# A hybrid decoder layer: the first stage without a barrier, x on its own queue, the modulation's weights in quarters

### Which function is being tuned?

```python
def mixer_layer(x, c, ...):                        # D_MODEL = 1024, 8 heads of 128
    mod = jax.nn.silu(c) @ ada_w + ada_b           # ada_w: 1024 x 3072
    shift, scale, gate = jnp.split(mod, 3, axis=-1)
    h = rmsnorm(x, norm_pre) * (1.0 + scale[:, None]) + shift[:, None]
    proj = h @ w_in                                # 1024 x 10256
    hA, cA, bA, zA, qkv, zB, beta_raw, alpha_raw, gA, gB = jnp.split(proj, offs, axis=-1)
    a_conv, new_buf_a = causal_dwconv(cA * hA, buf_a, conv_a_w)
    yA = ((bA * a_conv) * jax.nn.silu(zA)) @ w_out_a
    ...                                            # branch B: conv, gated delta rule, norm, gate
    merged = jax.nn.sigmoid(gA) * yA + jax.nn.sigmoid(gB) * yB
    y = x + gate[:, None] * rmsnorm(merged @ w_o, norm_post)
```

### Which lines change?

The first stage's instructions move into functions and run at the head of the second block, with no barrier between. SyncE issues the first four x tiles ahead of `vecs`, and the other x tiles ahead of the small tables, and no longer waits for the pieces of `ada_w`. Each piece of `ada_w` is loaded in four parts. The tiles `wA`, formerly loaded behind the barrier, are issued behind `ada_w`, ahead of `w_head`, and the masks before the barrier's former place. x tiles 4 to 7 move to another part of the arena, the turns 8 to 15 use four banks instead of six, and the planner is told when tokens and weights arrive.

```diff
@@ head_order
-                    first = f_tokens(nb) if u == 1 else [("F", 0, "lh1")] if u == 2 else []
+                    first = f_tokens(nb) if u == 1 else [("F", 0, "lh1")] if u == 2 else [("F", nb, "in")] if u == 0 else []
+                    if u == 0:
+                        first.append(("F", 0, "wh"))
...
     def f_squares():
+        for nb in range(2):
+            yield st("dma", ("F", nb, "in"), 0.5 + 3.2 * nb)
+        for j, us in ((0, 0.5), (1, 2.0), (3, 3.5), (2, 5.0)):
+            yield st("dma", ("F", j, "wA"), us)
+        yield st("dma", ("F", 0, "wh"), 9.0)
...
     def turn_bank(n):
-            return B[n % ROT] if n < 16 else B[2 + n % 4]
+            return B[n % ROT] if n < 8 else B[2 + n % 4]
@@ SyncE
-                sp.dma_start(out=vecs[:], in_=vecs_d).then_inc(s_vecs, 16)
-                sp.dma_start(out=hvb[:], in_=hvb_d).then_inc(s_hv, 16)
-                sp.dma_start(out=tri, in_=tri_d).then_inc(s_tri, 16)
-                sp.dma_start(out=sels, in_=sels_d).then_inc(s_tri, 16)
-                for g in range(4):
-                    sp.wait_ge(s_ada[g], 16)
-                    for i in ((0, 1), (2, 3), (4, 5), (6, 7, 8, 9, 10, 11, 12, 13, 14, 15, 16))[g]:
-                        sp.dma_start(out=fx[i] if i < 16 else fx[i][0:NS, :], in_=xp[i * 128:(i + 1) * 128, :] if i < 16 else xsm).then_inc(s_x[i], 16)
+            for i in range(4):
+                sp.dma_start(out=fx[i], in_=xp[i * 128:(i + 1) * 128, :]).then_inc(s_x[i], 16)
+            sp.dma_start(out=vecs[:], in_=vecs_d).then_inc(s_vecs, 16)
+            for i in range(4, NT):
+                if i == 16:
+                    sp.wait_ge(p_ct, 1)
+                sp.dma_start(out=fx[i] if i < 16 else fx[i][0:NS, :], in_=xp[i * 128:(i + 1) * 128, :] if i < 16 else xsm).then_inc(s_x[i], 16)
+            sp.dma_start(out=hvb[:], in_=hvb_d).then_inc(s_hv, 16)
+            sp.dma_start(out=tri, in_=tri_d).then_inc(s_tri, 16)
+            sp.dma_start(out=sels, in_=sels_d).then_inc(s_tri, 16)
@@ GpSimd
-                for i in range(4):
-                    g.dma_start(out=ada[i], in_=wt3(ada_w[i])).then_inc(s_ada[i], 16)
+            for i in range(4):
+                for k in range(0, 8, 2):
+                    g.dma_start(out=ada[i][:, k:k + 2, :], in_=wt3(ada_w[i])[:, k:k + 2, :]).then_inc(s_ada[i], 16)
...
+            for j in (0, 1, 3, 2):
+                g.dma_start(out=wA[:, j], in_=wt3(w_bra[0, j])).then_inc(s_wA[j], 16)
             g.dma_start(out=wts[0][:], in_=wt3(w_head[0])).then_inc(s_w[0], 16)
             g.dma_start(out=wab, in_=wt3(w_ab)).then_inc(s_wg, 16)
+            g.dma_start(out=maskb[:], in_=maskb_d).then_inc(s_mk, 16)
...
@@ TensorE: modulate, and the projections in the second block
-                    pe.wait_ge(s_ada[g], 16)
+                pe.wait_ge(s_ada[g], 64)
...
-                            if u == 1 and j == JS[0]:
-                                tokens_ready(pe, 2 + nb)
+                            if u < 2 and j == JS[0]:
+                                tokens_ready(pe, 2 * u + nb)
...
-                            if v == 1 and j == 0:
-                                tokens_ready(pe, 2 + nb)
+                            if v < 2 and j == 0:
+                                tokens_ready(pe, 2 * v + nb)
@@ the blocks
-        with nc.Block() as block:
             @block.sync
             def _(sp):
+                first_sync(sp)
...
```

More of the change, by code:

```diff
@@ L339, in branch_a @@
                             load = [k(f"w{j}")]
-                        yield st("pe", k(f"pa{j}", nb), 0.9, *load, *(f_tokens(nb) if v == 1 else []), reader=k(ev, nb))
+                        yield st("pe", k(f"pa{j}", nb), 0.9, *load, *(f_tokens(nb) if v == 1 else [("F", nb, "in"), ("F", j, "wA")] if v == 0 else []), reader=k(ev, nb))
                         yield st("pe", k(f"pb{j}", nb), 0.9, k(f"pa{j}", nb))
@@ L391, in f_rates @@
     def f_rates():
-        yield st("dma", ("F", 0, "wab"), 4.0)
+        yield st("dma", ("F", 0, "wab"), 10.0)
         for q, (i0, i1) in enumerate(RATES):
@@ L840, in build_nc @@
         p_f = count("p_f", "m0 m1"); a_f = count("a_f", "sq0 sq1 sqrt"); d_f = count("d_f", "ss eps rec y0 y1 add")
-        fx = [arena_t[:, i * D:(i + 1) * D] for i in range(8)] + [arena_t[:, ring_off + 2048 + i * D:ring_off + 2048 + (i + 1) * D] for i in range(4)]
+        fx = [arena_t[:, (zr0_off if i >= 4 else 0) + i % 4 * D:(zr0_off if i >= 4 else 0) + (i % 4 + 1) * D] for i in range(8)] + [arena_t[:, ring_off + 2048 + i * D:ring_off + 2048 + (i + 1) * D] for i in range(4)]
         fx += [wts[1][:].rearrange("p k n -> p (k n)").bitcast(F32)[:, i * D:(i + 1) * D] for i in range(2)]
@@ L847, in build_nc @@
         ada += [wts[1][:], arena_t[:, ring_off + 4096:ring_off + 6144].bitcast(BF16).rearrange("p (k n) -> p k n", k=8)]
-        c17 = arena_t[:, zr0_off:zr0_off + D]
+        c17 = fx[16]
         fjunk = [ot.bitcast(BF16), rso.bitcast(BF16)]
@@ L942, in evict_dve, with first_sync @@
                               op0=ALU.mult, op1=ALU.add).then_inc(d_ev, 1)
+        def first_sync(sp):
+            sp.dma_start(out=c17[0:1, :], in_=cp_d).then_inc(s_c, 16)
+            sp.dma_start(out=c17[1:17, :], in_=cs).then_inc(s_c, 16)
+            sp.dma_start(out=ident[:], in_=ident_d).then_inc(s_id, 16)
+            for i in range(4):
[8 more added lines that the diff above has]
+            sp.dma_start(out=sels, in_=sels_d).then_inc(s_tri, 16)
@@ new lines, in first_gpsimd @@
+        def first_gpsimd(g):
+            for i in range(4):
+                for k in range(0, 8, 2):
+                    g.dma_start(out=ada[i][:, k:k + 2, :], in_=wt3(ada_w[i])[:, k:k + 2, :]).then_inc(s_ada[i], 16)
+            g.memset(ones_f[:], 1.0).then_inc(g_ones, 1)
+            g.memset(ones_b[:], 1.0).then_inc(g_ones, 1)
+            g.memset(mean_b[:], 1.0 / 128).then_inc(g_ones, 1)
+            g.memset(epsc[:, 0:1], EPS).then_inc(g_ones, 1)
+            g.memset(epsc[:, 1:2], 128 * EPS * EPS).then_inc(g_ones, 1)
+            g.memset(epsc[:, 2:3], 128 * EPS).then_inc(g_ones, 1)
+            g.memset(ssx[:, 16:17], 1.0).then_inc(g_ones, 1)
+            for j in (0, 1, 3, 2):
+                g.dma_start(out=wA[:, j], in_=wt3(w_bra[0, j])).then_inc(s_wA[j], 16)
+            g.dma_start(out=wts[0][:], in_=wt3(w_head[0])).then_inc(s_w[0], 16)
+            g.dma_start(out=wab, in_=wt3(w_ab)).then_inc(s_wg, 16)
+            g.dma_start(out=maskb[:], in_=maskb_d).then_inc(s_mk, 16)
+            g.dma_start(out=sel24[:], in_=sel24_d).then_inc(s_mk, 16)
+            g.dma_start(out=mkb[:].rearrange("p t l n -> p (t l n)"), in_=mks_d).then_inc(s_mk, 16)
+            for i in (3, 7):
+                scale_x(g, i, i // 2)
@@ new lines, in first_scalar, with first_tensor, modulate @@
+        def first_scalar(act, tables):
+            act.wait_ge(s_c, 32)
+            tables.need("silu")
+            act.activation(out=c17[0:17, :], in_=c17[0:17, :], func=AF.Silu).then_inc(a_silu, 1)
+            for p in range(4):
+                square(act, 2 * p)
+                square(act, 2 * p + 1)
+                root(act, tables, p, 2 * p, 2 * p + 2)
+            act.wait_ge(d_mod.sem, d_mod.at(0, "ap"))
+            for n in range(0, 16, 2):
+                evict_act(act, n)
+        def first_tensor(pe):
+            def modulate(g):
+                pe.wait_ge(s_ada[g], 64)
+                if g >= 2:
+                    pe.wait_ge(d_mod.sem, d_mod.at(0, f"m{g - 2}"))
+                for j in range(4):
+                    for k in range(8):
+                        ins = pe.matmul(out=B[6 + g % 2][:, j * 17:(j + 1) * 17], lhsT=ada[g][:, k, j * 128:(j + 1) * 128], rhs=sc17[:, k, :],
+                                        start=(k == 0), stop=(k == 7))
+                ins.then_inc(p_mod, 1)
+            pe.wait_ge(s_id, 16)
+            pe.wait_ge(a_silu, 1)
+            for k in range(8):
+                ins = pe.transpose(out=B[6][:, k * 17:(k + 1) * 17], in_=c17[0:17, k * 128:(k + 1) * 128], identity=ident[0:17, 0:17])
+            ins.then_inc(p_ct, 1)
+            pe.wait_ge(d_ct, 1)
+            for g in range(3):
+                modulate(g)
+            for n in range(16):
+                if n == ROT:
+                    modulate(3)
+                if n % 8 == 0:
+                    for i in range(n // 2, n // 2 + 4):
+                        xh_ready(pe, i)
+                if n >= ROT:
+                    evicted(pe, n - ROT if n < 12 else n - 4)
+                turn(pe, n)
@@ new lines, in first_vector, with modulated @@
+        def first_vector(dve):
+            def modulated(g):
+                dve.wait_ge(p_mod, g + 1)
+                if g == 0:
+                    dve.wait_ge(s_vecs, 16)
+                d_mod.up(dve.tensor_tensor(out=modfm[:, 4 * g:4 * g + 4, :], in0=B[6 + g % 2][:, 0:68].rearrange("p (j n) -> p j n", j=4),
```

(58 more changed lines are left out.)

### Where does the old version spend its time?

The page is one execution under the profiler, slowest core; times in us unless marked ns, Lnnn a source line. Parts: engine busy times, 40 slices in busy tenths (PEclk is TensorE's granted clock), DMA queues, the critical chain, the costliest instruction groups (busy, mean ns, idle before and its releaser), DMA issues.

```text
span 1207.8 us, 28848 instructions; the slowest of 8 cores (1195.5 to 1207.8 us)
## 1 busy us (share of the span) xinstructions
PE 1060.1 (88%) x8864; PEld 566.2 (47%) x8864; DVE 757.9 (63%) x1379; ACT 715.5 (59%) x1552; POOL 464.1 (38%) x744
## 2 busy tenths in 40 slices
PE   1259999999999999999999998898789689999996
PEld 1235445555555555555555554454434434444442
DVE  0135787898998888779778888787524123332335
ACT  0454578787787888767776866577523233433333
POOL 1023244336445555645555546354614201111110
PEclk9979999999999999989989999898889789999998
DMA  8954235205304432545618324404750562221223
GB/s 143 294 99 84 44 64 72 50 10 87 54 9 72 88 51 43 97 82 79 119 26 149 67 87 63 101 8 120 224 177 1 168 157 71 78 109 58 71 70 139
DMA packets 58939, 108.28 MB, mean 90 GB/s; under 512 B 12876, under 2 KB 39116, under 8 KB 54888
## 3 DMA queue, kind: packets, MB, share of 16 engines
q0 software_dynamic: 9568, 44.36, 22.7%
q1 hardware_dynamic: 49224, 62.09, 17.0%
HBM read 114.17 MB, written 37.08 MB: 125 GB/s over the span
## 4 chain that ended last, share of the span: by engine, by line
PE 67%; issue 9%; ACT 6%; DVE 6%; DMA 3%; POOL 1%; DVEq 0%; ACTq 0%; SPq 0%; POOLq 0%
PE ps_B L1587 15%; PE ps_B L1522 14%; PE ps_B L1716 14%; PE ps_B L1499 4%; PE ps_B L1737 4%; PE ps_B L1638 2%; DMA sb_arena<-xbs_scratch 2%; PE ps_B L1648 2%; DVE sb_arena L2079 2%; ACT L63 1%; PE ps_B L1645 1%; DMA sb_arena<-za_scratch 1%; PE ps_B L1615 1%; PE ps_B L1628 1%; PE ps_B L1549 1%
## 5 line engine op out<-in xcount | busy, mean ns | idle before, releaser
L1587 PE MATMUL ps_B<-sb_hT,sb_arena 128*128 128x512 bf16 x1024 | 268.1, 386 | 16.1 <-DMA sb_arena<-w_bra 7.7
L1522 PE MATMUL ps_B<-sb_hT,sb_wt 128*128 128x512 bf16 x1024 | 268.3, 385 | 3.5 <-DVE sb_arena L2098 2.3
L2079 DVE SCALAR_TENSOR_TENSOR sb_arena<-sb_arena,sb_vecs 128x1024 f32<-128x1024 f32 x144 | 201.2, 1403 | 4.6 <-POOL sb_arena L1263 3.5
L63 ACT ACT_TABLE_LOAD x105 | 134.7, 1283 | 27.6 <-DVE sb_arena L2194 7.8
L1587 PEld LDWEIGHTS ps_B<-sb_hT,sb_arena 128*128 128x128 bf16 x1024 | 89.0, 99 | 106.2 <-issue 36.6
L1522 PEld LDWEIGHTS ps_B<-sb_hT,sb_wt 128*128 128x128 bf16 x1024 | 89.0, 98 | 83.7 <-issue 13.6
L1940 ACT ACTIVATE sb_arena<-ps_B 128x256 bf16<-128x256 f32 x224 | 87.0, 397 | 57.6 <-PE ps_B L1638 57.2
L1183 POOL TENSOR_TENSOR sb_hT<-sb_arena 128x512 bf16<-128x512 f32 x24 | 30.4, 1268 | 193.0 <-DVE sb_arena L2184 193.0
L1716 PE MATMUL ps_B<-sb_hT,sb_arena 128*128 128x512 bf16 (+1 forms) x512 | 97.1, 333 | 1.8 <-POOL sb_XBs L1357 1.8
L2163 DVE SCALAR_TENSOR_TENSOR sb_arena<-sb_arena,sb_egl,ps_B 128x128 bf16<-128x128 f32 x240 | 74.3, 340 | 31.8 <-PE ps_B L1671 29.9
L2184 DVE TENSOR_TENSOR sb_arena<-ps_B,sb_arena 128x512 f32<-128x512 f32 (+1 forms) x50 | 33.7, 674 | 96.0 <-PE ps_B L1716 95.9
(11 more groups left out here) (279 smaller groups left out, 2164.4 us busy)
## 6 DMA issues: line engine op xcount, KB each, us to landing
sb_arena<-xp SPq DMA_DIRECT2D x30, 512.0 KB, 10.3
sb_wt<-w_head POOLq DMA_DIRECT2D x8, 1024.0 KB, 10.8
sb_arena<-w_bra POOLq DMA_DIRECT2D x32, 256.0 KB, 5.7
S_s<-sb_arena SPq DMA_DIRECT2D x8, 1024.0 KB, 5.8
y_p<-sb_arena SPq DMA_DIRECT2D x16, 512.0 KB, 2.9
sb_arena<-ada_w POOLq DMA_DIRECT2D x5, 1024.0 KB, 17.9
za_scratch<-sb_arena SPq DMA_DIRECT2D x32, 128.0 KB, 3.8
gate_weights_bf<-w_gate POOLq DMA_DIRECT2D x8, 512.0 KB, 9.8
```

The lines of the kernel that those rows point to most:

```text
L63: self.act.preload_act_table_set(self.SETS[name])
L1522: ins = pe.matmul(out=B[0][:, :], lhsT=wt[:, k, j * 128:(j + 1) * 128], rhs=hT[:, k, t0:t0 + 512], start=(k == 0), stop=(k == 7))
L1587: ins = pe.matmul(out=B[1][:, :], lhsT=wA[:, j, k, :], rhs=hT[:, k, t0:t0 + 512], start=(k == 0), stop=(k == 7))
L2079: d_c[j].up(dve.scalar_tensor_tensor(out=acc, in0=pres[j][:, t:t + HW], scalar=vecs[:, V_CB + t * 24 + ch:V_CB + t * 24 + ch + 1], in1=acc ...
```

### How long did it take before?

| | before |
|---|---|
| median of 3 runs | 1209.74 us (1207.07 to 1342.08) |
| the profiled execution | 1209.65 us, span of its slowest core 1207.8 us |
| TensorE, VectorE, ScalarE, GpSimd busy | 88%, 63%, 59%, 38% |
| software queue, hardware queue, share of 16 DMA engines | 22.7%, 17.0% |
| chain that ended last | TensorE 67%, issue 9%, ScalarE 6%, VectorE 6%, DMA 3% |

### What happened to the run time?

The edit hardly moved the run time (-0.39%).

The kernel takes 1205.41 us after the change (median of 11 runs, 1202.84 to 1207.76) against 1211.54 us before. The ratio is 0.9961, 95% interval 0.9946 to 0.9977: 4.7 us faster, where 12.5 were forecast. The two medians lie 6.1 us apart because they include executions of the kernel before in a slower state of the chip (1342.08 and 1264.3 us among them), which the ratio leaves out. The profiled execution took 1202.84 us, its slowest core spans 1201.3 us.

A forecast was written before the change was run, and what follows sets the result against it. It took the nearly always busy DMA engines and the barrier with w_bra's load behind it to bound the opening: 7 us from each, 14 in all, less 1.5 given back, 1209.7 - 12.5 = 1197 us, range 1189 to 1206.

The forecast's parts named there:

- The 7 of the barrier and the load: Between first stage and projections: w_bra loaded early and no barrier start the projections 7 us earlier.
- the 7 of the first stage: Opening: x and weights sharing the DMA engines evenly make the projections start 7 us earlier.
- short weight packets make x and the weights share evenly: Opening's DMA queues: weight packets about as short as x's let both streams share evenly; the total stays.
- The ten turns behind the first eviction: End of the first stage: evictions start at 54.5 us and ten turns paced by them end near 62.
- the start of the projections carries to the end: Behind the opening: TensorE is busy nearly throughout, so the 14 us earlier start should shift the later work whole.
- the last piece of ada_w would be in at 53 us: Opening: four ada_w pieces need 24 us of service, x as much beside them; from 3 us about 51, 53 with tables.
- The time of x and the tables beside it: Opening's DMA: x takes as much as ada_w's 24 us; the tables move the end from about 51 to 53.
- The first eight x tiles: Opening: they land near 30 us, so squares, scalings and six turns are over before the last modulation.
- The danger that the forecast had named: Opening: x delays last ada_w piece and w_bra to about 70 us, re-planned order costs 10 us; about 1214 us.
- the work behind would shift whole: After the projections start: the work is the same and TensorE nearly always busy, so all 14 us carry through.

### Why was the prediction wrong: the opening waits for the sum of its transfers?

The forecast was 1197 us, 12.5 us less than before: the projections of branch A were to start 14 us earlier, 7 from a shorter first stage and 7 from the barrier and the load behind it. The kernel became 4.7 us faster. The 7 of the barrier and the load came; the 7 of the first stage did not.

**The main cause of the gain.** The change lets the weights of branch A (w_bra) and the masks load during the first stage, beside those of the heads (w_head), without a barrier that would wait for them. Before, the first stage ended at 69.16 us, w_bra was issued at 70.79 and landed 5.91 us later, and the projections began at 76.84. After, the first stage ends at 72.25 and they begin at 72.30. So 7.7 us between the two are gone and the stage itself became 3.1 us longer; by the median of the eight cores the start moved by 5.4 us (75.6 to 70.2), the last store of y by 5.0, the measured time by 4.7. With the barrier put back alone the kernel took 1216.29 us, 0.5% more than before the change; with the barrier back and w_head and the masks behind it, 1209.66 us, as much as before. With ada_w in whole pieces again it took 1205.57 us, the same as with quarters. The removed barrier, together with the early loads, is the gain; the quarters are not. How much of it is the barrier's is not shown: in the first of these runs the barrier waited for the masks, and in the second GpSimd's five loads behind the barrier delayed its memsets, for which TensorE waited 3.25 us on every core (0.84 before) at the first eviction. Within the gain lies also a faster start, which the forecast had not counted: on core 0 the first eight matmuls of the projections took 3.57 us before, at a granted clock of 0.5 after 7.68 us of idle time, and 1.89 us at 1.0 after the change, right behind the turns.

**The main cause of what is missing of the forecast.** Up to 62 us the 16 DMA engines are 94.5% busy before and 97.8% after; changing the order of the transfers decided only which one was late. Before, x was late and ada_w early; with the change ada_w is late and x early; with ada_w in whole pieces x is late again, and the time is the same. With three of the four parts of ada_w not loaded at all, and nothing else changed, the projections started 19.3 us earlier than after (50.9 against 70.2), close to the 22.6 us that the 3.15 MB left out cost at 7.2 us per MB. The kernel took 1184.95 us, 20 us less than after by the medians and 18 by the ratios to the kernel before (0.9809 and 0.9961). This shows that the amount to be transferred bounds the opening.

**What held.** The step that short weight packets make x and the weights share evenly held. From 20 to 34 us the software queue moved 645 packets and the hardware queue 647, where it was 311 and 311 before (the hardware queue's were those of the small tables). The mean packet of the software queue was 2.29 MB / 311 = 7.4 KB then and 1.17 MB / 645 = 1.8 KB now. Before, then after:

```profile
q0 software_dynamic: 311, 2.29, 97.3%
q1 hardware_dynamic: 311, 0.08, 4.7%
...
q0 software_dynamic: 645, 1.17, 59.0%
q1 hardware_dynamic: 647, 2.03, 44.9%
```

The Trainium skill, DMA: Bandwidth & Descriptors, section Queues, rings and completion order, says that each DMA engine takes its queues in turn and changes only at packet boundaries. By that rule, the trace agrees, to within two packets in 645. By time the shares are not quite even, 59.0% and 44.9%. The 7 us of the barrier and the load behind it held, 7.7 measured, and the projections did not wait for w_bra. The ten turns behind the first eviction, put at 7.5 us, took 7.6 (64.69 to 72.25). That the start of the projections carries to the end held for the change itself (5.4 us at the start, 5.0 at the last store).

**The first step that failed: the last piece of ada_w would be in at 53 us.** The last modulation began at 62.92. The forecast took 4 MB at the old price of 6.0 us per MB. The pieces are 4 x 1024 KB = 4.19 MB, and in short packets a MB took 7.2 us: 30.2 us of service, not 24. The time of x and the tables beside it was forecast well: 25.0 us by 57 us (43.9%), where 24 and 2 had been counted. With both taking turns all the way, the software queue had moved 4.16 MB by 57 us, so the average engine was done with ada_w only about then. The piece as a whole landed near 62.7, when 4.64 MB had been moved, some 0.45 MB of them from the transfers behind it: engines that are ahead go on with w_bra while the last ones still carry ada_w. This is read from the volumes; no view here shows the engines one by one. So the 9.7 us from 53 to 62.7 are about 4 for price and size and, by this estimate, 5.7 for trailing engines. The first eight x tiles, forecast to land near 30 us, came late as well: the eighth square ran at 40.55, which cost nothing, since ada_w was later still. The danger that the forecast had named, that x in an even share delays the last piece of ada_w, is what happened: with x tiles 8 to 15 held back the last modulation ran at 50.22. It had been put beside the forecast, at 1214 us, and not into its sum. The first stage was not 7 us shorter but 3.1 longer, which alone takes 10 us off the 14 by which the projections were to start earlier.

**The second step that failed: the work behind would shift whole, whatever moves the start.** With x tiles 8 to 15 held back until ada_w had landed, the last modulation ran at 50.22 and the projections started at 59.6 by the median, 16 us earlier than before and close to where the forecast had wanted them. The kernel took 1202.79 us, a ratio of 0.9938, half of what that should bring: by the first store of branch A 7.1 of the 16 us were left. TensorE's second group of projections waited 5.88 us for an eviction that stood behind the squares of x tiles that had not landed, and then ran at half the clock (3.57 us for eight matmuls at a granted clock of 0.5, against 1.89 at 1.0). The forecast looked only at what the first projection needs. The stage behind needs the other half of x, and in this order it landed later. Whether another order, or the squares behind the eviction, would keep more of the 16 us was not tried.

**On the barrier.** The forecast counted the barrier at what the trace before showed, w_bra behind it. It did not ask what the barrier would cost with the new loads in front of it. With it put back it opened only at 79.96 us, 1.3 us after the last mask had landed, though all work had ended at 73.5. This cost did not enter the forecast's sum, since the change removes the barrier, but it means that with a barrier the masks could not simply have been issued earlier. With the barrier back, w_bra issued early, and w_head and the masks behind the barrier, the kernel took as long as before (1209.66 us).

### What carries over to other kernels?

When a stage's DMA engines are full from its first to its last microsecond, first add up what everything that starts near its end waits for, not only its first instruction; a new order of transfers is worth the wait it takes away minus the one it makes. A cheap test is to leave out part of a load: here the start moved by 19.3 us where the part left out was worth 22.6. If it moves by about its share, the bytes are the bound and a new order brings little. And an early load in front of a block's end is free only if that end doesn't wait for it.

### What did the runs show of the hardware that was not expected?

- A block's end waited for GpSimd's outstanding transfers, though no instruction of the program waits for them there: with the barrier back it opened at 79.96 us with the last mask landing at 78.6, and at 71.90, 0.3 us behind the last work, with w_head and the masks moved behind it.
- Casting loads in packets of 1.8 KB on average took 7.2 us of the 16 engines per MB of output, instead of 6.0 in long packets (6.2 with ada_w in whole pieces again), with x on the same engines.
- TensorE's first projections ran at a granted clock of 0.5 behind 7.68 us of idle time (before) and at 1.0 right behind the turns (after): 3.57 and 1.89 us for the same eight matmuls.
- With the barrier back the projections started 8.5 us later than after (78.7 against 70.2) and the last store of y was 13.9 us later. The mean granted TensorE clock of the cores in that execution was 0.953 to 0.961, against 0.959 to 0.970 after. That fits the further loss in sign, but no run separated it, and its cause stays open.
- That some DMA engines trail the others by several microseconds in the opening is read from the volumes alone, and why they would was not tried.
